# Repeating the reciprocal row sums on GpSimd and transposing them on TensorE

## The diff under test

GpSimd copies the two inverse sums of a unit into a 128 x 128 block, each repeated over 64 columns, in one of two buffers per layer. TensorE waits for that copy and transposes the block, in place of two products of 64 columns each whose weights were the inverse column read 64 times. VectorE's reciprocal waits for the copy of three units earlier.

```diff
+             ("ptb_h", [P, 512], F32), ("ri_b", [P, 2, 2, HD], F32)],
...
+             ("kts_a", [P, 2, 160], F32), ("sbias_a", [P, 2, 160], F32), ("ri_a", [P, 2, 2, HD], F32)],
...
+        def inverse(layer, i):
+
+            return (hreg["ri_b"] if layer else x4["ri_a"])[:, i % 2, :, :]
...
+            def repeat_inverse(layer, i):
+
+                pool.wait_ge(p_rinv, NU * layer + i + 1)
+                if i >= 2:
+                    pool.wait_ge(p_tr, transposed(layer, i - 2))
+                pool.tensor_copy(inverse(layer, i), stat(2, i).unsqueeze(2).to_broadcast([P, 2, HD])).then_inc(p_wide, 1)
...
                 if n < NU:
                     set_sinks(n)
+                if 1 <= n <= NU:
+                    repeat_inverse(0, n - 1)
                 if n >= LAG + 1:
                     split_output(0, n - LAG - 1)
...
                 if n + 1 < NU:
                     add_masks(n + 1)
+                if 1 <= n <= NU:
+                    repeat_inverse(1, n - 1)
                 if n >= LAG + 1:
                     split_output(1, n - LAG - 1)
...
                         if b == "rinv":
-                            pe.wait_ge(p_rinv, NU * layer + i + 1)
-                            for r in range(2):
-                                mm = pe.matmul(tb[j % 2][HD * r:HD * (r + 1), P * k:P * (k + 1)],
-                                               stat(2, i, r).to_broadcast([P, HD]), ident[:], start=True, stop=True)
+                            pe.wait_ge(p_wide, NU * layer + i + 1)
+                            mm = pe.transpose(tb[j % 2][:, P * k:P * (k + 1)],
+                                              inverse(layer, i).rearrange("p r d -> p (r d)"), ident[:])
...
                         dve.wait_ge(p_exp, 2 * (NU * layer + n))
+                        if n >= 4:
+                            dve.wait_ge(p_wide, NU * layer + n - 3)
                         dve.reciprocal(stat(2, n - 1), stat(1, n - 1)).then_inc(p_rinv, 1)
```

More of the change, by code:

```diff
@@ L178, in build @@
              ("sb_vc", [P, HD], F32), ("sb_v", [P, 2, HD], F32), ("kts_b", [P, 272], F32), ("qs_b", [P, P], F32),
-             ("ptb_h", [P, 512], F32)],
+             ("ptb_h", [P, 512], F32), ("ri_b", [P, 2, 2, HD], F32)],
             [("skip_scm2", [P, SCW], F32), ("skip_m02", [P, 416], F32), ("skip_sc2", [P, 288], F32),
@@ L218, in build @@
             [("kt0", [P, T], F32), ("kt1", [P, T], F32), ("vf", [P, T], F32),
-             ("kts_a", [P, 2, 160], F32), ("sbias_a", [P, 2, 160], F32)],
+             ("kts_a", [P, 2, 160], F32), ("sbias_a", [P, 2, 160], F32), ("ri_a", [P, 2, 2, HD], F32)],
             [("skip_k", [P, 2 * T], F32), ("pta_v", [P, 2, 512], F32)],
@@ L620, in build @@
         p_rinv = sem("pair_row_sum_inverse_done")
+        p_wide = sem("pair_inverse_repeated")
         p_tr = sem("pair_probs_transposed")
```

## What the kernel has to compute

```python
def sink_softmax(logits, sink):
    m = jnp.maximum(jnp.max(logits, axis=-1, keepdims=True), sink)
    p = jnp.exp(logits - m)
    return p / (jnp.sum(p, axis=-1, keepdims=True) + jnp.exp(sink - m))

# layer 0, prompt
p = sink_softmax(jnp.concatenate([s_meta, s_band], axis=-1), sinks).astype(v.dtype)
o = einsum('bncgqm,bmcd->bnqcgd', p[..., :META], vm) + einsum('bncgqs,bnscd->bnqcgd', p[..., META:], vb)
# layer 1, prompt (s_sel: scores of the selected keys)
p = jax.nn.softmax(jnp.concatenate([s_meta, s_sel], axis=-1), axis=-1).astype(v.dtype)
o = einsum('bcgqm,bmcd->bqcgd', p[..., :META], vm) + einsum('bcgqn,bqncd->bqcgd', p[..., META:], vs)
```

## The kernel as it stood

| | |
|---|---|
| median of 3 runs | 3005.79 us |
| the profiled execution's own time | 3008.66 us |
| its span in the profile | 3006.8 us |
| TensorE products busy | 2885.0 us (96%) |
| TensorE weight loads busy | 2710.9 us (90%) |
| VectorE busy | 1523.5 us (51%) |
| ScalarE busy | 678.3 us (23%) |
| GpSimd busy | 895.4 us (30%) |
| granted TensorE clock, share of full | 0.981 |

### One profiled run, no edit

How to read it: one execution, slowest core, us unless ns; L and a number is a source line. 1 busy time by engine, 2 the same in 40 slices (tenths; PEclk the granted TensorE clock), 3 DMA queues, 4 the chain that set the end, 5 groups by cost and what they waited for, 6 DMA issues and landing times. The chain is left out here.

```text
span 3006.8 us, 47718 instructions
## 1 busy us (share of the span) xinstructions
PE 2885.0 (96%) x18405; PEld 2710.9 (90%) x18405; DVE 1523.5 (51%) x2727; ACT 678.3 (23%) x1324; POOL 895.4 (30%) x860
## 2 busy tenths in 40 slices
PE   8999999999999999998779899999999999999997
PEld 6977798999999999986579677789899999999996
DVE  5146615444444444445478877531644444444445
ACT  3035511000000000013366655531100000000002
POOL 4233333222222222223023754323222222222221
PEclk8999999999999999999989899999999999999998
DMA  4430011111111111113012000011111111111111
GB/s 121 72 88 10 21 29 36 43 35 38 39 42 42 42 42 42 42 35 122 6 33 56 28 13 9 20 72 43 36 43 41 36 42 42 42 42 39 38 35 73
DMA packets 178196, 129.66 MB, mean 43 GB/s; under 512 B 25313, under 2 KB 168353, under 8 KB 177846
## 3 DMA queue, kind: packets, MB, share of 16 engines
q1 hardware_dynamic: 178066, 127.90, 14.9%
HBM read 111.13 MB, written 15.16 MB: 42 GB/s over the span
## 5 line engine op out<-in xcount | busy, mean ns | idle before, releaser
L660 DVE TENSOR_TENSOR h<-h,ps_gemm 128x1170 f32<-128x1170 f32 x192 | 263.7, 1374 | 407.6 <-PE ps_gemm L1403 232.2
L1172 POOL CAST w_hi<-w_raw 128x1024 fp32r<-128x1024 f32 x120 | 124.8, 1040 | 1130.9 <-PE ps_gemm L1387 625.6
L1387 PE MATMUL ps_gemm<-xh,w_hi 128*128 128x390 f32 x1920 | 448.1, 341 | 0.0
L1387 PE MATMUL ps_gemm<-xh,w_lo 128*128 128x390 f32 x1920 | 448.1, 342 | 0.0
L1387 PE MATMUL ps_gemm<-xl,w_hi 128*128 128x390 f32 x1920 | 446.1, 340 | 0.0
L1387 PEld LDWEIGHTS ps_gemm<-xh,w_hi 128*128 128x128 f32 x1920 | 352.5, 189 | 0.0
L1387 PEld LDWEIGHTS ps_gemm<-xl,w_hi 128*128 128x128 f32 x1920 | 349.4, 189 | 0.0
L1387 PEld LDWEIGHTS ps_gemm<-xh,w_lo 128*128 128x128 f32 x1920 | 349.1, 189 | 0.0
L1175 POOL TENSOR_TENSOR w_lo<-w_raw,w_hi 128x1024 fp32r<-128x1024 f32 x120 | 287.4, 2395 | 17.4
L1353 PE MATMUL ps_gemm<-xl,w_hi 128*128 128x390 f32 (+1 forms) x1152 | 271.9, 345 | 0.0
L1403 PE MATMUL ps_gemm<-gu_lo,w_hi 128*128 128x390 f32 x1056 | 248.7, 344 | 0.0
(11 more groups left out here) (380 smaller groups left out, 4353.4 us busy)
## 6 DMA issues: line engine op xcount, KB each, us to landing
w_raw<-in_w_gate SPq DMA_DIRECT2D x44, 512.0 KB, 3.9
w_raw<-in_w_up SPq DMA_DIRECT2D x44, 512.0 KB, 3.9
w_raw<-in_w_down SPq DMA_DIRECT2D x44, 512.0 KB, 3.4
w_raw<-in_w_in_b SPq DMA_DIRECT2D x13, 512.0 KB, 4.0
w_raw<-in_w_qkv_a SPq DMA_DIRECT2D x10, 512.0 KB, 4.0
residual_park<-h SPq DMA_DIRECT2D x1, 4680.0 KB, 13.7
h<-residual_park SPq DMA_DIRECT2D x8, 585.0 KB, 8.6
out<-yt SPq DMA_DIRECT2D x9, 512.0 KB
```

The costliest lines, as they stand in the source:

```text
L660: dve.tensor_tensor(c3(h[:, m, :]), c3(h[:, m, :]), pse(j), ALU.add).then_inc(evac[j % 2], 1)
L1172: pool.tensor_copy(whi[c % 3][:], raw[c % 2][:]).then_inc(w_hi_done, 1)
L1387: mm = pe.matmul(ps[j % 2][:, m_, 0:CH], w[:, k, :], x[:, k, m_ * CH:(m_ + 1) * CH], start=(k == 0 and w is wh and x is XH), stop=(k == KT ...
```

## Measured

Run time stayed within half a per cent, up by 0.46%.

The changed kernel takes 3017.81 us, the median of five runs (3016.74 to 3024.63); the kernel before took 3005.78 us beside it (3003.42 to 3006.38). The ratio is 1.0046, with a 95% interval of 1.0032 to 1.0059: 12.0 us slower.

What follows compares the result with a forecast made beforehand. TensorE was taken to set the pace in both attention stages; 0.16 us a unit over 2 x 73 units gives at most 23 us, 80% counted as 18 us, hence 2988 us, range 2979 to 3000.

Steps and rivals of the forecast that it cites:

- the slack: Attention stages: inverse made one step, transposed the next; 0.3 us copy plus 0.1 us handover fit into 2.7 us or more.
- idle for 127 us of layer 0: GpSimd, layer 0: the added copies, 0.29 us a unit and 42 us in all, fall on an engine idle 127 us.
- The way it could go wrong: GpSimd's in-order queue: repeat delays output split and next sinks, 0.25 us a unit, 36 us over 146 units, about 3024 us.
- Slower by over 0.2%: Whole kernel: the outcome of a time more than 0.2% above the kernel before, chance 0.05.
- The gain: Attention stages of both layers: 80% of TensorE's saving counted, 18 us, the rest lost where TensorE waits for VectorE or copies.
- TensorE's saving: TensorE, each attention unit: 0.27 us of half-width products go, 0.11 us of transpose comes; 0.16 us saved, at most 23 us.

## Looking back

### Why the prediction was wrong

**The main cause.** The changed kernel is 12.0 us slower (3017.8 against 3005.8 us) since the new copy on GpSimd closes a ring through TensorE, VectorE and GpSimd in the first units of layer 1's attention stage. There the probabilities of a unit fill a single PSUM bank, and in the program the value products of a unit come right behind the transposes of the unit two places later. GpSimd works its program in order: it splits the output of those products (0.29 and 0.46 us), adds a later unit's mask (0.42 and 0.72 us), then repeats the inverse (0.29 us), and TensorE can't go on to the next products without it. A unit takes 3.7 us instead of 2.0, TensorE's loads wait up to 1.84 us for the block in each, its granted clock falls from 2.4 to 1.2 GHz for some 27 us (units 5 to 8 then take 4.4 to 4.7 us each), and layer 1 loses 16.6 us in sixteen units. Moving GpSimd's split one step later, with all the same work, took the kernel from 3017.8 to 2996.4 us and the unit to 1.98 us; leaving the first 12 units of each layer as they were took it to 2992.0 us. Both are below the 3006.4 us that the kernel before took beside them. In layer 0 the same ring shows in three units (TensorE's loads wait 3.4 us there), but the share of the ring in the 3.8 us lost at that layer's start is not shown: the granted clock is low there also in the kernel before, and stayed low for 27 us in the trace with the split one step later.

**The step that failed: the slack.** The prediction said that the inverse is made in one step and transposed in the next, so that a copy of 0.3 us and a handover fit into a step of 2.7 us or more. That counted the copy alone. What has to fit is all that stands between the reciprocal and the copy in GpSimd's queue, some 1.8 us in the first tile of layer 1 (from the inverse at 1676.51 to the copy's start at 1678.33), in a step of 2.0 us. And the split in that queue waits for value products that TensorE makes only behind the transpose of the block before, so the 1.8 us can't run ahead of TensorE. The step of 2.7 us that was read lies at 343 us, in a later tile with two banks to a unit, where a whole unit lies between the split and the copy; there the reasoning holds (behind 198 us TensorE's loads wait for no block in layer 0), but no timeline row that the prediction rests on lies in a first tile. That GpSimd was idle for 127 us of layer 0 was no help: it idled while waiting for outputs, which is just what the copy then had to stand behind. The Trainium skill's page "TensorE: Matmul & The Clock Gate" (Architectural detail: the array is 16× 32×32, not 1× 128×128) says of the engines' queues that "GPSIMD is per-Q7 strict FIFO", that is, in order on each of the cores that GpSimd is made of; the trace agrees, since the ready inverse waited from 1676.51 to 1678.33 behind the split and the mask.

**The way it could go wrong was named, but the wrong way round.** The prediction feared that the repeat, standing ahead of the split and of the next unit's sinks, would hold those up, by 0.25 us in every unit, with 3024 us. What counts is what stands ahead of the repeat; the cost is about 2 us a unit in the seven units from 3 to 9 of layer 1 (15.1 us together), 1.5 us in all from there to unit 18 and 3.8 us in the units 3 to 9 of layer 0; of the others nearly all gain, most of them 0.1 us. Slower by over 0.2%, which is what came, got a chance of 5%.

**The gain was right in kind, about a quarter too large.** The prediction put TensorE's saving at no more than 0.16 us a unit and counted on 80% of that, 18 us. From unit 9 on in layer 0 and unit 18 on in layer 1 the changed kernel gains 0.10 us a unit, 11.8 us in 117 units; over all 146 units that would be 14.6 us. The size that was off is the saving itself, not the share of it: from the load of the last transpose of probabilities (343.56 before, 342.30 now) to the first value product it is 0.53 us before and 0.37 now, the predicted 0.16 less (the prediction calls that product a key product). But the change of tile width, whose pause of 0.17 us has moved in front of these eight products, makes them take 0.66 us instead of 0.61, and of the 0.16 us about 0.11 are left.

**The clock was left out.** The kernel before had no low clock in layer 1's units, and the prediction set nothing down for one. With TensorE kept busy by extra transposes in the pauses, the granted clock stayed at 1.00 and layer 1 took 330.7 us instead of 335.8: about 5 us of the loss are the clock's, which falls because of the pauses. That is the reading of one trace; the total time of that kernel, 3018.0 us, did not show it. The Trainium skill's page "TensorE: Matmul & The Clock Gate" (What's actually happening) says that the clock is set by how busy the engine has lately been; the fall to 0.50 behind units in which TensorE's products were busy for 2.4 of 4 us agrees.

### What to carry to other kernels

Before a small task is put on an engine that has idle time, follow the queue of that engine: what stands ahead of the task, what that waits for, and whether it waits for work that comes behind the task's own reader. Do it at the tightest units of a stage, here its first, and not only at a typical one. Where a ring shows, changing the order on the helping engine can be enough: here one step of delay for the split turned 12 us lost into 10 us gained. And where a stage has pauses, compare the granted clock of the two traces before a difference of a few microseconds is put down to the change.

### What the hardware showed that was not expected

VectorE's reciprocal of 128 columns took 0.94 us, its reciprocal of 2 columns 0.16 us: 0.0062 us a column, where a copy of 512 columns by the same engine took 0.69 us (the changed kernel, out of PSUM). Repeating the finished inverse, 0.29 us on GpSimd, is therefore far cheaper here than inverting the repeated sum. In layer 1 of the changed kernel TensorE's granted clock fell to half though its loads never waited for more than 1.84 us at a time in these units, and it came back some 27 us later, after the pauses had gone.
